# The rows of the first pair of experts, turned on TensorE by 0/1 matrices in place of a gather

### What is the reference?

```python
h2 = rmsnorm(x, ln2)                       # 512 x 1024, f32
g_idx = argmax(h2 @ w_group + b_group)     # one of 4 groups
e_logits = (h2 @ w_expert + b_expert)[its group]
top_v, top_i = top_k(e_logits, 2)          # two of the group's 8 experts
comb = g_prob[g_idx] * softmax(top_v)
for e in range(32):
    hid = silu(h2 @ w_gate[e]) * (h2 @ w_up[e])
    out += combine[:, e] * (hid @ w_down[e])
return rmsnorm(x + out, ln_f)
```

### What was edited?

The plan gets new items: after the last tile's pick, "earlier" (the part of the last rank that sums over the three earlier tiles), "first" for tiles 0 to 2, then the rank's last product, then "first" for tile 3. Item "first" of tile i is eight products: a 128x128 block of the tile's h2 rows as the stationary operand, and `placed[:, i, :]`, the 0/1 matrix of 128 tokens by 128 places of the first pair, as the moving one. They add up in two banks over the four tiles, after a product of zeros that opens each bank. All four tiles of h2 rows stay in SBUF (tiles 2 and 3 in `sc`). The gather and the turning of pair 0 are gone, as are the two products with 512 columns whose result nobody read in item ("slot", 3, 1). The memset of the gather's buffers is split, half of it ahead of the last tile's "ln2". The signals of the first gather now belong to pair 1.

```diff
@@ -135,7 +135,8 @@
 
     last = NT - 1
     plan += [("slot", last - 1, 0), ("route", last, 0), ("h2T", last, 1), ("ln2", last), ("route", last, 1),
-             ("gain", last), ("norm2", last), ("pick", last), ("rank", last),
+             ("gain", last), ("norm2", last), ("pick", last), ("earlier", last), *(("first", i) for i in range(last)),
+             ("rank", last), ("first", last),
              ("slot", last, 0), ("slots", 0), ("others", last), ("slot", last, 1), ("slots", 1), ("count",),
              ("weights", last - 1), ("weights", last)]
     return plan
@@ -279,6 +280,9 @@
         gain2 = sqh[:, 0:KC]
         lnfb = gb[:, 0, 2:4, :].rearrange("p a b -> p (a b)")
         yrow = hrow
+
+        hrows = [hrow[:, i, :] for i in range(2)] + [sc[:, 2 * i:2 * i + 2, :].rearrange("p a s -> p (a s)") for i in range(2)]
+        placed = qk[:, 1, 0, :].rearrange("p (i s) -> p i s", i=NT)
         gate_act, hid, hidT = (sc[:, z, :].rearrange("p (j f) -> p j f", j=2) for z in range(3))
         zeros = junk[:].bitcast(F32)
         gate_sums = hrow[0:NT * H, 0, 0:P]
@@ -352,6 +356,7 @@
         s_dnlast = [sem(f"s_dnlast{h}") for h in range(2)]
         s_gatelast, s_choice, s_choiceT, s_chosen = map(sem, ("s_gatelast", "s_choice", "s_choiceT", "s_chosen"))
         s_dhalf, s_ylast, s_comb, s_fin = map(sem, ("s_dhalf", "s_ylast", "s_comb", "s_fin"))
+        s_placed = sem("s_placed")
         s_gate, s_asked = map(sem, ("s_gate", "s_asked"))
 
         def landed(eng, item, n=1):
@@ -483,7 +488,7 @@
                     load_down(sp, 2, 0)
                     load_gate_up(sp, 3, 1, (0,))
                 sp.wait_ge(s_h2, i + 1)
-                sp.dma_start(h2_d[i * P:(i + 1) * P, :], hrow[:, i % 2, :]).then_inc(s_h2out[i], 16)
+                sp.dma_start(h2_d[i * P:(i + 1) * P, :], hrows[i]).then_inc(s_h2out[i], 16)
                 if i == 1:
 
                     sp.wait_ge(s_pv, n_pv)
@@ -624,6 +629,9 @@
                         pool.memset(zeros, 0.0).then_inc(s_zeros, 1)
                 elif kind == "ln2":
                     i = item[1]
+                    if i == NT - 1:
+                        pool.wait_ge(s_score, len(parts))
+                        pool.memset(xg[:, 1], 0.0).then_inc(s_xzero, 1)
                     pool.wait_ge(s_sq2, i + 1)
                     inverse_root(rs[:, 1, i:i + 1], ms[:, 1, i:i + 1], 1.0).then_inc(s_rs2, 1)
                 elif kind == "onorm" and item[1] // 4 == B:
@@ -631,9 +639,6 @@
                     inverse_root(onrm[:, 1, :], onrm[:, 0, :], 1.0 / HD).then_inc(s_ors, 1)
 
 
-            pool.wait_ge(s_score, len(parts))
-            pool.memset(xg, 0.0).then_inc(s_xzero, 1)
-
 
             def gather(pair):
                 pool.indirect_dma_start(out=xg[:, pair % 2], out_offset=None, in_=h2_d[:, :],
@@ -644,9 +649,11 @@
             for i in range(NT):
                 pool.wait_ge(s_h2out[i], 16)
             pool.wait_ge(s_idx, 1)
-            gather(0)
+            gather(1)
             pool.memset(asked[:], 0.0).then_inc(s_asked, 1)
-            gather(1)
+            pool.wait_ge(s_mt, 2)
+            pool.memset(xg[:, 0], 0.0).then_inc(s_xzero, 1)
+            pool.wait_ge(s_xzero, 2)
             pool.wait_ge(s_idx, 2)
             pool.wait_ge(s_dest, 1)
             pool.wait_ge(s_yzero, 16)
@@ -766,7 +773,7 @@
                     i = item[1]
                     act.wait_ge(s_gain, 2 * i + 2)
                     act.wait_ge(s_rs2, i + 1)
-                    act.activation(hrow[:, i % 2, :], hrow[:, i % 2, :], ACT.Copy, scale=rs[:, 1, i:i + 1]).then_inc(s_h2, 1)
+                    act.activation(hrows[i], hrows[i], ACT.Copy, scale=rs[:, 1, i:i + 1]).then_inc(s_h2, 1)
                 elif kind == "weights":
                     i = item[1]
                     act.wait_ge(s_top, i + 1)
@@ -775,12 +782,12 @@
                     act.activation(gsc[:, i, 1:2], picks[:, i, 1:2], ACT.Exp, scale=-1.0,
                                    bias=picks[:, i, 2:3]).then_inc(s_gexp, 1)
 
-            def rows_to_chunks(q, j):
+            def rows_to_chunks(q, j, banks=tbank):
 
                 for z in range(2):
                     act.wait_ge(s_mt, 2 * q + (z + 1))
                     act.activation(xgT[:, 8 * j + 4 * z:8 * j + 4 * z + 4, :],
-                                   tbank[z][:].rearrange("p (c t) -> p c t", c=4), ACT.Copy).then_inc(s_mx, 1)
+                                   banks[z][:].rearrange("p (c t) -> p c t", c=4), ACT.Copy).then_inc(s_mx, 1)
 
             def rows_out(it, j, first=False):
 
@@ -799,7 +806,8 @@
                 rows_to_chunks(q + 1, (j + 1) % 2)
                 rows_out(*pair_before(it, j), first=before_first)
 
-            rows_to_chunks(0, 0)
+            rows_to_chunks(0, 0, obank)
+            act.wait_ge(s_h2out[2], 16)
             act.wait_ge(s_gu, 1)
             act.activation(gate_act[:, 0, :], sbank[0][:, 0:FE], ACT.Silu).then_inc(s_silu, 1)
             rows_to_chunks(1, 1)
@@ -1019,23 +1027,43 @@
                                          start=(c == 0), stop=(c == KC - 1))
                     if z:
                         last.then_inc(s_rfull, 1)
-                elif kind in ("rank", "count"):
-
-                    i = item[1] if kind == "rank" else NT
-                    o = open_r(R_AT[item])
-                    for z in range(min(i, NT - 1) + 1):
+                elif kind in ("earlier", "rank", "count"):
+
+                    i = NT if kind == "count" else item[1]
+                    tiles = range(min(i, NT - 1) + 1)
+                    if item == ("rank", NT - 1):
+                        o, tiles = sbank[R_AT[item] % 2], tiles[NT - 1:]
+                    elif kind == "earlier":
+                        o, tiles = open_r(R_AT[("rank", i)]), tiles[0:i]
+                    else:
+                        o = open_r(R_AT[item])
+                    for z in tiles:
                         pe.wait_ge(s_pick, z + 1)
                         own = kind == "rank" and z == i
                         last = pe.matmul(o[:, 0:E], before[:] if own else upto[:, P:2 * P], mem[:, z, :],
                                          start=(z == 0), stop=(z == min(i, NT - 1)))
-                    last.then_inc(s_rfull, 1)
+                    if kind != "earlier":
+                        last.then_inc(s_rfull, 1)
+                elif kind == "first":
+
+
+                    i = item[1]
+                    if i == 0:
+                        pe.wait_ge(s_onorm, 4 * NT)
+                        pe.wait_ge(s_xzero, 1)
+                        for z in range(2):
+                            pe.matmul(obank[z][:], xg[:, 1, 0:P // 2].bitcast(BF16), spread[:, 0:512], start=True, stop=False)
+                    pe.wait_ge(s_h2, i + 1)
+                    pe.wait_ge(s_placed, i + 1)
+                    for z in range(2):
+                        for c in range(4):
+                            last = pe.matmul(obank[z][:, c * P:(c + 1) * P], hrows[i][:, (4 * z + c) * P:(4 * z + c + 1) * P],
+                                             placed[:, i, :], start=False, stop=(i == NT - 1 and c == 3))
+                        if i == NT - 1:
+                            last.then_inc(s_mt, 1)
                 elif kind == "slot":
                     i, z = item[1:]
                     o = open_r(R_AT[item])
-                    if item == ("slot", NT - 1, 1):
-
-                        for _n in range(2):
-                            pe.matmul(obank[1][:], ident[:], upto[:], start=True, stop=True)
                     pe.wait_ge(s_spread, i + 1 + z)
                     for q in range(PAIRS)[near[z] if i == NT - 1 else slice(PAIRS)]:
                         last = pe.matmul(o[:, 3 * q:3 * q + 3], spread[:, q * P:(q + 1) * P], token[:, i, :],
@@ -1043,11 +1071,10 @@
                     last.then_inc(s_rfull, 1)
 
 
-            def turn_rows(q, j, first):
+            def turn_rows(q, j):
 
                 for z in range(2):
-                    if not first:
-                        pe.wait_ge(s_mx, 2 * q + (z - 1))
+                    pe.wait_ge(s_mx, 2 * q + (z - 1))
                     for c in range(4):
                         last = pe.transpose(tbank[z][:, c * P:(c + 1) * P],
                                             xg[:, j, (4 * z + c) * P:(4 * z + c + 1) * P], ident[:])
@@ -1154,8 +1181,8 @@
 
             def next_rows(it, j):
 
-                pe.wait_ge(s_xg[(j + 1) % 2], 16 * (it + j) + 16)
-                turn_rows(2 * it + j + 1, (j + 1) % 2, False)
+                pe.wait_ge(s_xg[(j + 1) % 2], 16 * it + 16)
+                turn_rows(2 * it + j + 1, (j + 1) % 2)
 
             def pair_steps(it, j, first=False, early=False, before_first=False):
 
@@ -1166,8 +1193,6 @@
 
             pe.wait_ge(s_tempty, T_N)
             pe.wait_ge(s_pempty, P_N)
-            pe.wait_ge(s_xg[0], 16)
-            turn_rows(0, 0, True)
             pe.wait_ge(s_rempty, R_N)
```

(10 more changed lines are left out.)

### What did one profiled run look like?

One profiled execution on the slowest core, in us unless ns is written; L12 is line 12 of the kernel. 1 busy time (PEld: TensorE's weight loads), 2 busy tenths in 40 slices (PEclk: granted clock), 3 DMA queues, 4 the chain that ended last, 5 costly groups with the idle time before them and its releaser, 6 DMA issues.

```text
span 631.5 us, 7363 instructions
## 1 busy us (share of the span) xinstructions
PE 558.6 (88%) x2668; PEld 292.3 (46%) x2668; DVE 202.3 (32%) x641; ACT 143.5 (23%) x358; POOL 54.6 (9%) x85
## 2 busy tenths in 40 slices
PE   3999999999998999899999699998777778689875
PEld 2744446644675654444555456543222223235432
DVE  1212233345554552333657831131000000000147
ACT  3200223322342461323222212121010111111202
POOL 3000000000000000000000120211111111110103
PEclk9999999999998999999999869999888889799988
DMA  8599690200007001521014659999999999999983
GB/s 307 163 308 342 240 331 1 66 1 1 1 7 327 2 1 67 220 80 68 33 48 183 270 215 423 356 361 420 418 417 417 417 415 415 419 410 384 414 324 143
DMA packets 49779, 148.92 MB, mean 236 GB/s; under 512 B 9182, under 2 KB 21486, under 8 KB 41428
## 3 DMA queue, kind: packets, MB, share of 16 engines
q1 hardware_dynamic: 40924, 140.05, 57.5%
q0 software_dynamic: 4464, 8.10, 3.4%
q10 hardware_dynamic: 4360, 0.36, 0.6%
HBM read 140.36 MB, written 16.29 MB: 248 GB/s over the span
## 4 chain that ended last, share of the span: by engine, by line
PE 68%; DMA 20%; DVE 4%; issue 2%; SPq 2%; POOL 1%; ACT 1%; DVEq 0%; POOLq 0%; ACTq 0%
DMA ring<-in_w_up_dram 18%; PE bank_P L903 17%; PE bank_S L1096 9%; PE bank_P L1000 8%; PE bank_P L914 7%; PE bank_S L942 4%; PE bank_T L957 3%; PE bank_S L1076 3%; PE bank_O L977 2%; PE bank_P L907 2%; PE bank_O L1148 2%; PE bank_P L1148 2%; DMA ring<-in_w_in_dram 2%; SPq L379 1%; PE bank_S L1018 1%
## 5 line engine op out<-in xcount | busy, mean ns | idle before, releaser
L903 PE MATMUL bank_P<-hT,ring 128*128 128x512 f32 x256 | 120.7, 605 | 0.0
L1096 PE MATMUL bank_S<-ring,gb 128*64 128x512 f32 x352 | 88.5, 661 | 29.5 <-DMA ring<-in_w_up_dram 17.3
L1096 PEld LDWEIGHTS bank_S<-ring,gb 128*64 128x64 f32 x352 | 27.5, 152 | 90.2 <-issue 90.2
L732 ACT ACTIVATE sc<-sc,negmax 128x128 f32<-128x128 f32 (+3 forms) x80 | 44.3, 554 | 102.8 <-DVE negmax L1424 102.7
L903 PEld LDWEIGHTS bank_P<-hT,ring 128*128 128x128 f32 x256 | 45.2, 191 | 46.0 <-issue 44.4
L1424 DVE CUSTOM_DVE_ANT_0 sc<-bank_S,gb 128x128 f32<-128x128 f32 (+3 forms) x80 | 36.3, 489 | 80.3 <-PE bank_S L942 39.4
L1000 PE MATMUL bank_P<-ring,xo 128*128 128x512 f32 x128 | 59.2, 597 | 0.0
L914 PE MATMUL bank_P<-ring,hT 128*128 128x256 f32 x192 | 48.0, 394 | 1.8 <-DMA ring<-in_w_in_dram 1.2
L1577 DVE COPY sc<-bank_S 128x256 f32<-128x256 f32 x16 | 6.8, 424 | 130.0 <-PE bank_S L1104 130.0
L681 ACT ACTIVATE pt<-bank_T 128x128 f32<-128x128 f32 (+3 forms) x64 | 27.3, 429 | 66.2 <-PE bank_T L957 65.9
L914 PEld LDWEIGHTS bank_P<-ring,hT 128*128 128x128 f32 x192 | 35.7, 196 | 11.6 <-issue 6.0
(11 more groups left out here) (206 smaller groups left out, 581.0 us busy)
## 6 DMA issues: line engine op xcount, KB each, us to landing
ring<-in_w_gate_dram SPq DMA_DIRECT2D x30, 1024.0 KB, 12.9
ring<-in_w_up_dram SPq DMA_DIRECT2D x30, 1024.0 KB, 19.1
ring<-in_w_down_dram SPq DMA_DIRECT2D x30, 1024.0 KB, 22.0
ring<-in_w_in_dram SPq DMA_DIRECT2D x11, 1024.0 KB, 13.8
ring<-in_w_out_dram SPq DMA_DIRECT2D x4, 1024.0 KB, 10.7
y_scratch<-junk SPq DMA_DIRECT2D x1, 4096.0 KB, 16.8
ring<-y_scratch SPq DMA_DIRECT2D x8, 512.0 KB, 8.9
gb<-table_scratch SPq DMA_DIRECT2D x3, 1024.0 KB, 8.7
```

The source lines that it names most:

```text
L732: act.activation(e, e, ACT.Exp, bias=negmax[:, t:t + 1], scale=-1.0, accum_out=lsum[:, t:t + 1]).then_inc(s_exp, 1)
L903: last = pe.matmul(o[:], w[:, step, (g % 2) * P:(g % 2 + 1) * P], hT[:, step, :], start=(step == 0), stop=(step == KC - 1))
L1096: last = pe.matmul(half_of(sbank[j], z), x_of(c), gate_up(b)[:, c, :, :], start=(c == 0), stop=(c == KC - 1))
```

### What were the times without the change?

| what | value |
|---|---|
| time, median of three | 634.27 us |
| the profiled execution's own time | 633.27 us |
| its span in the trace | 631.5 us |
| TensorE busy | 558.6 us (88%) |
| VectorE busy | 202.3 us (32%) |
| ScalarE busy | 143.5 us (23%) |
| GpSimd busy | 54.6 us (9%) |
| mean granted TensorE clock | 0.959 of full |
| HBM rate over the span | 248 GB/s |
| HBM rate, 424 to 600 us | 413 GB/s |
| granted TensorE clock, 358 to 374 us | 0.50 of full |
| granted TensorE clock, 376 to 424 us | 1.00 of full |

### What was expected?

The prediction took one serial chain, last pick to first gate and up products, to set the end. Their start 0.7 us later, against half of up to 1.8 us from the clock, summed to about zero: 634.2 us, 630.6 to 637.4.

### What happened to the run time?

Change in run time: +0.86%.

The changed kernel took 638.06 us (median of 12, 634.62 to 641.00) against 632.64 us for the kernel before (median of 12, 631.02 to 635.24). The ratio is 1.0086, 95% interval 1.0061 to 1.0111: slower by 5.4 us. In a second comparison the same two kernels stood at 637.97 and 632.99 us, ratio 1.0076 (1.0041 to 1.0110).

A forecast was written before the change was run, and what follows sets the result against it.

The forecast's parts named there:

- the serial chain that sets the end: From last pick through rank, slots, gather and transposes of pair 0 to first gate and up products; shifts reach the end whole.
- an f32 product of 128 columns costs two instructions and about 0.23 us: On TensorE: price of each of the 32 added products, taken from eight instructions in 0.92 us; 24 products make 5.5 us.
- the rank comes 2.5 us later: Behind the last pick: zeros and 24 products go into 3.36 us idle, so the last rank follows 360.02 by some 2.5 us.
- the first gate and up products start 0.7 us later: At the first pair: after list, comparison, slots and count, these products were summed to start at 371.3 us, 0.7 later.
- filling the idle time keeps the clock up and returns about 0.9 us: On TensorE, first pair's products: filling may keep the clock up, returning up to 1.8 us; half of it counted.
- a sum of about zero: Whole kernel: first gate and up products 0.7 us later, against half of up to 1.8 us from the clock; 634.2 us.
- The slow side that was named: Added products at half clock cost 0.46 us each, rank some 5 us later still, kernel 639 us; slower given 0.13.

### Why was the prediction wrong?

The forecast was no change, 634.2 us within 630.6 to 637.4; the two kernels measured 638.06 and 632.64 us, ratio 1.0086 (1.0061 to 1.0111).

The main cause: the serial chain that sets the end grew by 3.2 to 3.8 us in three traces that have the changed order, all its products and both side costs named below. Its largest piece is the place of the last tile's rank product, on which the list of tokens and everything behind it waits. It stands in TensorE's order behind 24 new f32 products that take 6 to 7 us in a hole of 3.36 us. Measured from a mark that both kernels have, the start of the last tile's second group of route products, the rank is used after 9.34 us and not 5.78, and the first gate and up products start 2.1 us later (17.75 against 15.66 us), although a gather and eight transposes are gone. With those 24 products left out they start at 15.63 us and the kernel took 635.98 us against 637.97. The second piece is a table load on ScalarE, and with it a memset beside the list: with these two side costs moved off the chain the kernel took 635.19 us. With both edits it took 631.47 us, 0.9978 of before (0.9954 to 1.0003), so the two together are the whole loss, and neither alone is. By the times the side costs weigh at least as much as the 24 products; by the traces they weigh less (0.8 to 1.4 us), and that difference stays open.

A kernel that computes all 32 products took 632.33 us, 0.9982 of before (0.9951 to 1.0013), with the side costs moved and the rank put ahead of all but eight of them. With the side costs moved and the old order it took 635.19 us, 1.0019 (0.9990 to 1.0047). The traces of these two differ by 3.37 us on the chain: 0.93 is the earlier start of the first gate and up products, and 2.45 is that these ran at full clock.

Point by point:

- **That the serial chain sets the end, and a shift in it reaches the end: right.** Releasing two loads that the change had delayed left the time at 637.07 us. With the early products left out and the side costs moved, the kernel was back at 631.47 us against 632.09 for before.
- **That an f32 product of 128 columns costs two instructions and about 0.23 us: nearly right, in part by luck.** The price came from four products of only 36 columns (0.92 us). Eight of 128 columns took 2.02 us at full clock, 0.25 each, and 3.4 to 3.75 us where the clock was mostly at half.
- **That the rank comes 2.5 us later: right in kind, too small.** Against the mark it came 3.56 us later. The 24 products took 6.98 us in one trace and 6.05 in another, not 5.5, partly at half clock.
- **That the first gate and up products start 0.7 us later: too small.** They start 2.1 us later against the mark (17.75 against 15.66 us). The excess arose ahead of the slot products, which came 5.5 us later and not 4.0.
- **That filling the idle time keeps the clock up and returns about 0.9 us: this is the step that failed.** It was counted against the delay to make a sum of about zero, and nothing came back. The clock fell at 357 us although TensorE was working, and fell once more at about 371 us behind a wait of 2.88 us, and the first gate and up products took 9.62 and 8.97 us in two traces, not less than the 8.93 of before, instead of about 8.0. The filling sat where the clock fell in any case, and left bare the later wait, ahead of those products. When products were put into that wait, and up to the first gate and up products, the clock fell all the same but was full again in time, and those took 7.07 us. The change also took two unread products out of the later wait; what that did to the second fall no run tells.
- **Not foreseen: the table load.** ScalarE got a wait of its own between its copies and its Silu, and the table load then stood behind the next wait, at the end of the gate and up products. This term stood in no sum. The load took 1.28 us and lengthened the stretch between the first and the second pair's products by 1.01 us; with the wait placed ahead of the copies, TensorE's idle time there fell from 1.37 to 0.34 us. The Trainium skill, "ScalarE: Activation LUTs", section "What ACT_TABLE_LOAD costs", states about 1283 ns for the load itself; the trace agrees with 1.28 us.
- **Not foreseen: the memset beside the list.** VectorE's small cast took 0.89 instead of 0.17 us while GpSimd cleared 128x1024 values. Moving the memset away brought 0.17 back, but only 0.3 us of it reached the first products. The Trainium skill, "SBUF — State Buffer", section "Who interferes with whom", states that a cast on VectorE can, in modes that use two ports, contend with GpSimd for a pair of ports that they share, and that whoever issues first holds it for the whole instruction while the other is blocked. The trace agrees in this: the memset began 0.11 us ahead of the cast, and the two ended within 0.04 us of each other.
- **The slow side that was named, 639 us by a clock that falls while the added products run, was the right mechanism in part.** The fall came and cost some 1 us there, not 5. That 639 us lies near the measured 638.06 is luck: the rest of the loss is the order, the table load, and in one of two traces the second fall.

Against the 3.2 to 3.8 us on the chain, the medians differ by 5.4 and 5.0 us, with intervals that reach down to 3.9 and 2.6. Whether the last one or two microseconds are chance or belong to the change was not settled: the stretch in which the kernel waits for weights, from about 425 us to the end, took anything from 204.4 to 208.5 us in the eight traces (206.7 before), which hides an effect of this size. A fall of the clock at 304 us, ahead of anything the change does, costs some 1.5 us in three of the seven traces of kernels with the change or a part of it; the single trace of before has none, which is too little to say that before is free of it.

### What carries over to other kernels?

When work is moved into an engine's idle time, look at what stands behind it in that engine's order. A hole of 3.4 us in front of a small product on which everything waits does not hold 6 us of work; the small product goes first, and the filling is cut up and spread over the waits behind it. In this kernel the filling that paid was the one right ahead of the long products (7.07 us for them and not 9.52): the clock fell there too, but it fell on the filling and was back when they began. The filling one wait earlier did not have this effect. And a new wait on ScalarE between two functions can push a table load from idle time onto the chain.

### What did the runs show of the hardware?

- The granted clock fell to half while TensorE was busy without a gap (2.00 us of 2.00 at 0.50, 358 to 360 us). What lay before the fall was a stretch of partial work: 1.33 us busy of 2.00 from 354 to 356 us, with one gap of 0.85 us. In the kernel before it fell at the same place (0.82 from 356 to 358 us, and 0.75 in the changed kernel), so the work that filled the gap behind it did not hold it.
- It did so again with the 16 products right ahead of the first gate and up products: 0.61 and 0.54 from 366 to 370 us with TensorE busy for all of it, and 1.00 from 370 to 372. Ahead of this fall, from 360 to 364 us, TensorE had been busy for 2.30 us of 4.00, with gaps of 1.04 and 0.91 us.
- The same program met a fall at 304 us in one execution and not in another (4.12 against 2.65 us for six instructions); the effect of an edit of 2 us was hidden by it in single spans. Distances between two marks near the change repeated better: 29.12 and 29.20 us in two executions whose chain had the same work, 29.75 in a third; and 17.75, 17.77 and 17.78 us to the start of the first gate and up products.
